# Layer 1's inputs turned by VectorE and GpSimd out of x, chunk by chunk, in place of TensorE transposes

**Profiler page.** The page is one execution under the profiler, slowest core; times in us unless marked ns, Lnnn a source line. Parts: engine busy times, 40 slices in busy tenths (PEclk is TensorE's granted clock), DMA queues, the critical chain, the costliest instruction groups (busy, mean ns, idle before and its releaser), DMA issues. The chain is left out here.

```text
span 2477.9 us, 30911 instructions
## 1 busy us (share of the span) xinstructions
PE 2436.3 (98%) x11702; PEld 2040.4 (82%) x11702; DVE 1730.3 (70%) x2118; ACT 1184.8 (48%) x1573; POOL 703.9 (28%) x948
## 2 busy tenths in 40 slices
PE   8999999999999999999999999999999989999998
PEld 7898887888888887888888888888888878888786
DVE  5887876677787876766566666666666676666665
ACT  5557664454445444344443434443454444444543
POOL 1000223133432600533253053224315023223330
PEclk9999999999999999999999999999999999999999
DMA  7545445687767785887588677768846657777663
GB/s 241 168 137 149 150 145 184 193 266 251 253 217 243 261 277 170 270 268 250 170 255 259 207 244 243 236 210 261 251 144 188 196 177 230 229 224 226 200 209 135
DMA packets 254469, 531.80 MB, mean 215 GB/s; under 512 B 16376, under 2 KB 26944, under 8 KB 254192
## 3 DMA queue, kind: packets, MB, share of 16 engines
q1 hardware_dynamic: 253120, 526.06, 67.3%
q0 software_dynamic: 896, 3.20, 0.4%
q10 hardware_dynamic: 304, 0.57, 0.1%
HBM read 527.67 MB, written 2.10 MB: 214 GB/s over the span
## 5 line engine op out<-in xcount | busy, mean ns | idle before, releaser
L1714 DVE TENSOR_TENSOR w_lo<-raw,w_hi 128x1024 fp32r<-128x1024 f32 x804 | 993.9, 1241 | 538.2 <-ACT w_hi L1315 534.2
L1045 PE MATMUL proj<-w_hi,h 128*128 128x512 f32 (+1 forms) x3080 | 1225.0, 398 | 10.0 <-DVE h L1861 4.3
L1315 ACT ACTIVATE w_hi<-raw 128x1024 fp32r<-128x1024 f32 x804 | 847.7, 1058 | 766.0 <-PE proj L1047 727.1
L1047 PE MATMUL proj<-w_hi,h 128*128 128x512 f32 (+1 forms) x3080 | 1199.1, 389 | 0.0
L1046 PE MATMUL proj<-w_lo,h 128*128 128x512 f32 (+1 forms) x3080 | 1197.1, 389 | 0.0
L2024 POOL COPY slot<-stage 32x256 f32<-32x256 f32 x640 | 481.3, 752 | 816.4 <-DVE stage L1731 780.9
L1045 PEld LDWEIGHTS proj<-w_hi,h 128*128 128x128 f32 x3080 | 579.9, 188 | 128.5 <-issue 9.9
L1047 PEld LDWEIGHTS proj<-w_hi,h 128*128 128x128 f32 x3080 | 579.0, 188 | 122.3
L1046 PEld LDWEIGHTS proj<-w_lo,h 128*128 128x128 f32 x3080 | 580.2, 188 | 114.8 <-issue 1.7
L2024 POOL COPY mixed<-stage 32x256 f32<-32x256 f32 x256 | 180.8, 706 | 325.0 <-DVE stage L1924 310.8
L1875 DVE SCALAR_TENSOR_TENSOR mod_acc<-raw,vec,mod_acc 128x1024 f32<-128x1024 f32 x192 | 256.7, 1337 | 0.0
(11 more groups left out here) (236 smaller groups left out, 1493.2 us busy)
## 6 DMA issues: line engine op xcount, KB each, us to landing
raw<-in_a_w_in SPq DMA_DIRECT2D x320, 512.0 KB, 4.7
raw<-in_mod_w SPq DMA_DIRECT2D x192, 512.0 KB, 4.4
raw<-in_w_in_odd SPq DMA_DIRECT2D x128, 512.0 KB, 4.5
raw<-in_b_w_in SPq DMA_DIRECT2D x128, 512.0 KB, 4.3
raw<-in_w_in_even SPq DMA_DIRECT2D x100, 512.0 KB, 3.7
raw<-in_w_out_even SPq DMA_DIRECT2D x32, 512.0 KB, 4.3
raw<-in_w_out_odd SPq DMA_DIRECT2D x32, 512.0 KB, 5.9
raw<-in_a_w_out SPq DMA_DIRECT2D x32, 512.0 KB, 4.4
```

The costliest lines, as they stand in the source:

```text
L1045: pe.matmul(o, x_hi[:, xs], hi[:, kk, :], start=start, stop=False)
L1047: done = pe.matmul(o, x_lo[:, xs], hi[:, kk, :], start=False, stop=stop)
L1315: act.activation(m.w_hi[u.n % SPLIT_N][:, 0:size], m.raw[i][:, 0:size], ACT.Copy).then_inc(s.hi_ready, 1)
L1714: dve.tensor_tensor(m.w_lo[ring][:, 0:size], m.raw[i][:, 0:size], m.w_hi[ring][:, 0:size].bitcast(F32), ALU.subtract).then_inc(s.lo_dve, 1)
```

**Old kernel.**

- three timed runs: 2480.95, 2480.8, 2479.74 us (median 2480.8)
- profiled execution: 2479.68 us, its span in the trace 2477.9 us
- PE, PEld: 2436.3 us (98%), 2040.4 us (82%)
- DVE, ACT, POOL busy: 1730.3 us (70%), 1184.8 us (48%), 703.9 us (28%)
- DMA: 531.80 MB, 215 GB/s mean

**Task.**

```python
def even_layer(x, ...):                       # layer 0
    h = rmsnorm(x, ln).astype(x.dtype)
    proj = h @ w_in                           # 2048 x 6400
    ...
    y = jnp.concatenate([ya, yb], axis=-1).astype(x.dtype) @ w_out
    return x + y

def odd_layer(x, ln, w_in, w_out):            # layer 1
    h = rmsnorm(x, ln).astype(x.dtype)        # x * rsqrt(mean(x^2) + eps) * ln
    cq, ck, cv, cg = jnp.split(h @ w_in, 4, axis=-1)
    oc = stick_breaking_attention(heads(cq), heads(ck), heads(cv))
    y = (oc * jax.nn.silu(cg.astype(jnp.float32))).astype(x.dtype) @ w_out
    return x + y
```

**Modification.** The item "hin" of layer 1 no longer uses TensorE or a PSUM bank. A new item "xturn" stands right behind the "resid" of each of layer 0's four output chunks: DVE transposes the 32x32 blocks of `x_res` into `stage` (two instructions), and GpSimd makes the 16 copies into `mixed`, whose contents layer 0 has read by then. ACT's hi half and DVE's lo half then read `mixed` in SBUF in place of the PSUM bank. The slots of layer 1's "hin" are now the chunk's last slot plus 6 at the earliest, so that pairs 6 and 7, which need chunk 3, stand at slot e+6.

```diff
-ORDER = [..., "turn", "resid", "sum", ...
+ORDER = [..., "turn", "resid", "xturn", "sum", ...
...
         if layer == 1:
-            slot = max(free, first - PAIRS + 2) if p < PAIRS - 2 else first + p - PAIRS + 3
+            slot = max(free, h["outs"][p // 2].last + 1 + TURN_SLOTS)
...
             plan.at(c.last if c.tail else c.last + 1, "resid", chunk=c, layer=c.layer, n=c.col // CHUNK)
+            if c.layer == 0:
+                plan.at(c.last + 1, "xturn", chunk=c)
...
             elif it.layer == 1:
-                w.wait_ge(s.x_done, it.pair // 2 + 1)
+                continue
...
+                if it.layer == 1:
+                    w.wait_ge(s.turned, it.chunk.turn_out)
+                    src = m.mixed_pair(it.pair)[:, j]
...
+                done = act.activation(m.in_tiles(hi[:, j, :]), src, ACT.Copy, scale=m.col(k))
...
+                    src = m.mixed_pair(it.pair)[:, j] if it.layer == 1 else m.in_tiles(banks[j][:, part])
+                    done = dve.scalar_tensor_tensor(out=m.in_tiles(lo[:, j, :]), in0=src, scalar=m.col(row + k),
+                                                    in1=m.in_tiles(hi[:, j, :]).bitcast(F32), op0=ALU.mult, op1=ALU.subtract)
...
+        elif kind == "xturn":
+            c = it.chunk
+            w.wait_ge(s.x_done, c.out_n)
+            w.wait_ge(s.turned, c.turn_out - 1)
+            for tile in range(TILES):
+                blocks = m.stage[:, :].rearrange("p (g t h j) -> p t g h j", g=QUAD, t=TILES, j=FOLD)[:, tile, :, :, :]
+                xs = m.x_res[:, tile, c.col:c.col + CHUNK].rearrange("p (h g j) -> p g h j", g=QUAD, j=FOLD)
+                done = dve.transpose(blocks, xs)
+            done.then_inc(s.stage_full, 1)
...
-        elif kind == "turn" or kind == "gate":
+        elif kind in ("turn", "xturn", "gate"):
             c = it.chunk
             n, into = (c.turn_n, m.turn_into) if kind == "turn" else (c.turn_out, m.turn_out_into)
```

More of the change, by code:

```diff
@@ L238 @@
     count: int
-ORDER = ["rows", "squares", "split", "mod_start", "mod", "unit", "evac", "turn", "resid", "sum", "row", "gate", "mod_fold", "mod_cols",
+ORDER = ["rows", "squares", "split", "mod_start", "mod", "unit", "evac", "turn", "resid", "xturn", "sum", "row", "gate", "mod_fold", "mod_cols",
          "xn", "hin", "pv", "av", "ho", "ho_copy", "ho_sum", "ho_norm", "ho_scale", "ex", "zp", "wm", "tr", "rc", "hout", "mod_gate", "hg_mm", "hg_cross", "keysT", "queryT", "kT_copy", "qT_copy",
@@ L482, in make_plan @@
     ends.append(outs[-1].last)
+    first_outs = outs
     halves(plan, 0, zs, gated, order, -1, h)
@@ L505, in make_plan @@
     gated = gates(plan, zs, done)
+    h["outs"] = first_outs
     halves(plan, 1, zs, gated, range(PAIRS), ends[-1], h)
@@ L594, in make_plan @@
         plan.at(slot, "split", unit=u)
+    plan.x_chunks = first_outs
     number(plan, s, h)
@@ L606, in number @@
                 it.chunk.turn_n = turns
-            elif kind == "gate":
+            elif kind == "gate" or kind == "xturn":
                 turns += 1
@@ L659, in number @@
         elif kind == "hin":
-            it.mm_n = n
+            if it.layer == 1:
+                it.chunk = plan.x_chunks[it.pair // 2]
+            else:
+                it.mm_n = count["hin_mm"] = count.get("hin_mm", 0) + 1
             if it.layer >= 2:
                 it.ready = count["val"] = count.get("val", 0) + 1
-            use(it, kind, it.banks, s.h_done, it.n + 1)
+            if it.layer != 1:
+                use(it, kind, it.banks, s.h_done, it.n + 1)
         elif kind == "qk":
@@ L775, in halves, with in_tiles @@
         return self.h[:, place, :, 0, :], self.h[:, place, :, 1, :]
+    def in_tiles(self, a):
+        return a.rearrange("p (a n) -> p a n", a=TILES)
     def mixed_pair(self, pair):
@@ L1375, in scalar_program @@
                 k = (V_LN_EVEN, V_LN_ODD)[it.layer] + it.pair * UNIT_K + j
[L1376 to L1379, removed]
+                if it.layer == 1:
+                    w.wait_ge(s.turned, it.chunk.turn_out)
+                    src = m.mixed_pair(it.pair)[:, j]
+                else:
+                    if j == 1 or not it.fine:
+                        w.wait_ge(s.h_mm, it.mm_n)
+                    src = m.in_tiles(m.bank(it.banks[j if it.fine else 0])[:, part])
+                done = act.activation(m.in_tiles(hi[:, j, :]), src, ACT.Copy, scale=m.col(k))
                 if it.fine and j == 0:
@@ L1820, in vector_program @@
             hi, lo = m.halves(place)
-            banks = [m.bank(it.banks[j if it.fine else 0]) for j in range(UNIT_K)]
+            banks = [m.bank(it.banks[j if it.fine else 0]) for j in range(UNIT_K)] if it.layer != 1 else []
             parts = [(slice(j * SEQ, (j + 1) * SEQ), it.pair * UNIT_K + j) for j in range(UNIT_K)]
@@ L1830, in vector_program @@
                         w.wait_ge(s.h_hi, it.n + 1)
-                    done = dve.scalar_tensor_tensor(out=lo[:, j, :], in0=banks[j][:, part], scalar=m.col(row + k),
-                                                    in1=hi[:, j, :].bitcast(F32), op0=ALU.mult, op1=ALU.subtract)
+                    src = m.mixed_pair(it.pair)[:, j] if it.layer == 1 else m.in_tiles(banks[j][:, part])
+                    done = dve.scalar_tensor_tensor(out=m.in_tiles(lo[:, j, :]), in0=src, scalar=m.col(row + k),
+                                                    in1=m.in_tiles(hi[:, j, :]).bitcast(F32), op0=ALU.mult, op1=ALU.subtract)
                     if it.fine and j == 0:
```

**After the run.** Run time stayed within half a per cent, up by 0.24%.

| | before | changed |
|---|---|---|
| median of 10 runs each | 2480.38 us | 2486.35 us |
| lowest and highest | 2478.58, 2481.44 | 2483.35, 2487.32 |
| span of the profiled execution | 2477.9 us | 2485.2 us |

The ratio is 1.0024, with a 95% interval of [1.0016, 1.0033]: the changed kernel is slower by 6.0 us (4.0 to 8.2 by the interval), against a forecast of +5.7 us.

A forecast was written before the change was run, and what follows sets the result against it. TensorE, busy for 98% of the span, was taken to bound the kernel. 2.9 (row's wait, gain included) + 0.8 (pair 6) + 2.0 (clock) = +5.7 us gave 2486.5 us, +0.23%, with 8 in 10 between 2483.6 and 2490.4.

The forecast's parts named there:

- The removal: Seam of layers 0 and 1: 32 TensorE transposes in six places go, worth 3.5 us, 2.6 of it ahead of unit e+1.
- Chunks 0 to 2: Layer 0's first three output chunks: their turns are hidden from TensorE but for 0.2 us charged, bounds 0 and 1.0.
- the rival of late copies: Chunks 0 to 2: their copies take up to 15.49 us a group and run late too; +10.5 us, 2491.3 us, chance 12%.
- Chunk 3 and the row: Layer 1's sum and row wait behind chunk 3's 16 copies; TensorE idles 6.7 us, unit e+4 starts late: +2.9 us.
- Pair 6: Ahead of unit e+7: its lo half stands behind the split of e+9, so TensorE waits +0.8 us (bounds 0.5, 1.3).
- The clock: Behind the row's pause TensorE's granted clock falls to 1.2 GHz for a stretch: +2.0 us (bounds 0.8 and 3.1).

The follow-up runs named there:

- Experiment 2: Changed kernel without any turn of x (no DVE transposes, no GpSimd copies), layer 1's inputs left uncomputed: 2477.09 us, ratio 0.9988 to the kernel before.
- Experiment 8: Changed kernel with only chunks 0 to 2 turned; pairs 6 and 7 keep TensorE's transposes at their old slots: 2477.25 us, ratio 0.9988 to the kernel before.
- experiment 3: Changed kernel with 8 of chunk 3's 16 GpSimd copies, half of pairs 6 and 7 unfilled: 2482.58 us, ratio 1.0006 to the kernel before.
- experiment 1: Kernel before with the four turns of x added and TensorE's transposes kept, nothing reading the turned data: 2490.87 us, ratio 1.0044 to the kernel before.
- Experiment 4: Changed kernel with six unused fp32 matmuls on TensorE ahead of layer 1's row, filling the pause: 2484.21 us, ratio 1.0017 to the kernel before.
- experiment 5: Changed kernel with layer 1's sum and row three slots later: 2482.05 us, ratio 1.0011 to the kernel before.
- experiment 7: Changed kernel without layer 1's diagonal matrices and row, whose result no instruction reads: 2480.98 us, ratio 1.0001 to the kernel before.
- experiment 6: Changed kernel with chunk 3's turn moved behind the sum, so GpSimd raises the power first: 2484.40 us, ratio 1.0018 to the kernel before.
- experiment 9: The version of experiment 8 without layer 1's diagonal matrices and row: 2477.83 us, ratio 0.9990 to the kernel before.
- experiment 10: Kernel before without layer 1's diagonal matrices and row, TensorE's transposes kept: 2480.66 us, ratio 1.0003 to the kernel before.

**Why the prediction came out right.**

**The removal** was put at -3.5 us. Experiment 2 gives -3.6, and the trace of the changed kernel -2.8 for 24 of the 32 transposes, forecast 2.6. Right, 0.1 to 0.2 us too small. Experiment 8's -3.3 us for the same 24 has an interval of 2 us to either side and says no more.

**Chunks 0 to 2.** Forecast start 407.0, copies of 11.4 and 12.5 us for chunks 0 and 2, waits of 1.7 us on DVE and 3 us on ACT, next to nothing on TensorE. The trace shows 407.17, 11.15 and 12.03, 1.64 and 2.97 us, and no wait of TensorE. Chunk 0's duration came out by luck, though. The rule behind it, 6.36 us of copies plus DVE's busy time, is off in both its parts. The forecast counted 5 us of DVE, four splits, and left out chunk 1's addition and squares; DVE worked 6.66 us in that stretch, with which the rule gives 13.0 us against the 11.15 measured. For chunk 1 it gives 15.1 against 12.59, for chunk 2 15.8 against 12.03. The copies by themselves are longer than 6.36: in experiment 3 eight copies fewer, beside a DVE that stands still, are 3.60 us less, so 16 undisturbed copies take about 7.2 us (an estimate from that). On top of this each us of DVE's work added not 1 but 0.5 to 0.8 us: 8.00 us beside 1.02 of DVE, 10.66 beside 4.90, 11.54 beside 6.10, 12.59 beside 8.74. Experiment 8 shows that the copies of chunks 0 to 2 cost nothing; the rival of late copies fell with it.

**Chunk 3 and the row.** Forecast: copies from 461.9, 7.7 us, row at 470.85, a pause of 6.7 us. Measured: 461.57, 8.00, 471.06, 6.99. Unit e+4 started 3.5 us later than before (471.91 against 468.42) where the forecast had 3.0; 0.3 us of this is the row at the low clock. Shown as the cause by experiments 1 (the turn alone brings the pause), 3 (half the copies, half the pause) and 8 (none, no pause).

**Pair 6.** Forecast +0.8 us, measured 0.63. In this kernel it is due to the new slots; experiment 2 has it without a single copy.

**The clock.** Forecast +2.0 us. Unit e+4 took 1.95 us more than its 2.75, and the row took 471.91 - 471.06 = 0.85 us where 0.55 did before: 2.25 us. Experiment 4 gives 2.1 us by time and 2.3 by its trace. That the clock falls was reasoned from two pauses of three, but the size was only the middle of two earlier falls, and that it came within 0.3 us is in part luck: the falls at this seam cost 1.6 us in experiment 5, 1.7 in experiment 7 and 2.9 in experiment 6. The third pause, behind which the clock stayed up before, is followed by a fall in four of the twelve profiled executions (last section). Put together, -3.8 (the transposes and the 0.2 us at the row) + 7.0 + 0.6 + 2.3 is +6.1 us; +6.0 was measured.

**What the prediction didn't see** is how firmly this seam is bound. It names one place at which chunk 3's copies are late. Experiments 6 and 7 show that with the row served first or gone the same copies are late for pair 6; in experiment 5 they are so by way of the row, which ACT copies ahead of the hi halves. Nothing then holds DVE still while they run, and they take 10.7 to 11.5 us. The last chunk of layer 0 stands in `stage` at 461.6 and its pair 6 is wanted some 11 us later (in experiment 7 the copies start at 462.32 and TensorE is free for unit e+7 at 472.98), with 8 to 11.5 us of copies, the hi half, and a split and the lo half in between. TensorE's transposes need 0.44 us of its time at each of those places and none of that delay.

That the transposes' full 3.5 us could be had together with the turn of chunk 3, by another number or order of copies, I haven't tried.

**What to carry to other kernels.**

Work that leaves the bound engine is worth its pace there (here 0.44 us for four transposes), and its replacement is free only where its latency (8 to 12.6 us here) fits between the moment its input is ready and the first use; check the last piece of a stream by itself, since it has the least room, and what stands behind it in the same queue. Price a queue's copies by what the neighbour engine does in that very stretch, and again after each edit, since a neighbour that was standing still will work once its wait is gone. Where the pieces differ in room, change only those that have it: here three chunks of four. And before you plan around a wait, look who reads the result that it is for: here nobody did.

**What the runs showed of the hardware that I had not expected.**

- **The length of a pause doesn't decide whether the clock falls.** The pause that ends at 382.11 us in the kernel before, long before the seam, is in all twelve profiled executions, 3.15 to 3.20 us long. The clock stayed at 1.00 in eight of them, those of the kernel before and of the changed one among them, and fell to 0.50 in four (experiments 6, 8, 9 and 10), in one within the pause and in three behind it. One window each of the kernel before and of experiment 8, at the same place and with the same work in hand:

```profile
383.00:384.00 1.00, 1.00 (x6) 0.82 (x5) 1.00 (x2) 0.00 (x0) 0.94 (x2) 1.00 0.82 133
```

```profile
383.00:384.00 1.00, 1.00 (x4) 0.77 (x3) 1.00 (x2) 0.00 (x0) 0.94 (x2) 0.50 0.67 209
```

  The clock also fell behind or within shorter pauses: one of 2.88 us (experiment 7), where it fell only after TensorE had worked again for 1.3 us, and in experiment 5 two of 1.49 and 2.27 us with only the row between them. Which pause is followed by a fall I can't say from these runs.
- **The stretch at 1.2 GHz varies from one execution to another** behind pauses of the same length. At the seam of layers 2 and 3, behind 3.84 or 3.85 us in all twelve executions, it lasted 3.4 us in six and 6.8 us in the other six. The window of the changed kernel's profile there:

```profile
1998.00:2001.00 3.00, 3.00 (x8) 2.33 (x8) 2.51 (x3) 2.90 (x5) 0.00 (x0) 0.50 0.00 0
```

  Where TensorE is always busy, 3.4 us at half clock lose 1.7 us. So a single profile of this kernel can be off by one or two us at each such pause for a reason that isn't the change's.
- **The same 16 copies** took 8.00 us beside a DVE busy for 1.02 us, and 10.66 and 11.54 beside its splits (experiments 5 and 7), in one and the same place of the program. DVE pays too: beside the copies its split of 1.23 us took up to 1.41, as here at 444.17 in the changed kernel:

```profile
444.17 1.41 DVE L1730 TENSOR_TENSOR w_lo<-raw,w_hi 128x1024 fp32r<-128x1024 f32 x1
```
